# RWKV recurrence: the first blocks made by VectorE and turned ones copied by ScalarE, the state awaited in two halves, and three elementwise operations moved in the queues

**Profile.** One profiled execution on the slowest core, in us unless ns is written; L12 is line 12 of the kernel. 1 busy time (PEld: TensorE's weight loads), 2 busy tenths in 40 slices (PEclk: granted clock), 3 DMA queues, 4 the chain that ended last, 5 costly groups with the idle time before them and its releaser, 6 DMA issues.

```text
span 4149.0 us, 58823 instructions
## 1 busy us (share of the span) xinstructions
PE 3618.8 (87%) x25664; PEld 3006.3 (72%) x25664; DVE 1688.5 (41%) x2612; ACT 1477.6 (36%) x2442; POOL 942.3 (23%) x439
## 2 busy tenths in 40 slices
PE   6993569999969998877999999899777788999997
PEld 5883467776758888765888888678466667888885
DVE  2005434564246677655121213512377562111125
ACT  3114334455444545334221212423366433122122
POOL 3210024343400000043322213332000233222222
PEclk9995679899979999988999999899798889999998
DMA  3110022345431010031211112224422321111112
GB/s 123 61 46 8 0 76 86 112 128 157 135 109 54 33 64 33 23 127 56 66 51 46 51 48 75 86 102 155 172 92 88 111 71 66 46 51 46 51 56 86
DMA packets 135056, 316.44 MB, mean 76 GB/s; under 512 B 11504, under 2 KB 60912, under 8 KB 133648
## 3 DMA queue, kind: packets, MB, share of 16 engines
q1 hardware_dynamic: 134800, 312.69, 22.3%
HBM read 249.21 MB, written 63.44 MB: 75 GB/s over the span
## 4 chain that ended last, share of the span: by engine, by line
PE 74%; DVE 14%; ACT 8%; issue 2%; DMA 1%; POOL 1%; SPq 0%; DVEq 0%; ACTq 0%
PE psum L480 57%; PE psum L2217 5%; DVE arena_float L3245 2%; PE psum L2132 1%; PE psum L2341 1%; PE psum L3119 1%; DVE tmp L2748 1%; PE psum L3159 1%; ACT x_t L703 1%; PE psum L538 1%; DVE rena_float L523 1%; DVE x_t L666 1%; ACT arena_float L3195 1%; PE psum L1106 1%; ACT arena_float32r L412 1%
## 5 line engine op out<-in xcount | busy, mean ns | idle before, releaser
L480 PE MATMUL psum<-arena_float32r,arena_float32r 128*128 128x512 f32 x11328 | 2635.6, 395 | 108.9 <-POOL arena_float32r L419 46.0
L480 PEld LDWEIGHTS psum<-arena_float32r,arena_float32r 128*128 128x128 f32 x11328 | 2152.2, 191 | 583.7 <-POOL arena_float32r L419 49.9
L419 POOL TENSOR_TENSOR arena_float32r<-rena_float,arena_float32r 128x1024 fp32r<-128x1024 f32 x340 | 825.1, 2430 | 1677.3 <-ACT arena_float32r L412 1677.2
L412 ACT CAST arena_float32r<-rena_float 128x1024 fp32r<-128x1024 f32 x340 | 354.0, 1044 | 589.5 <-DMA rena_float<-in_w_down 298.7
L2748 DVE TENSOR_TENSOR tmp<-tmp 128x512 f32<-128x512 f32 x128 | 103.4, 839 | 508.5 <-ACT tmp L2735 508.5
L2217 PE MATMUL psum<-rena_float,rena_float 64*64 64x64 f32 x7168 | 242.6, 230 | 33.4 <-DVE rena_float L2263 19.0
L2217 PEld LDWEIGHTS psum<-rena_float,rena_float 64*64 64x64 f32 x7168 | 234.6, 145 | 45.7 <-DVE rena_float L2263 20.1
L2735 ACT ACTIVATE tmp<-psum 128x512 f32<-128x512 f32 x128 | 71.2, 595 | 467.3 <-PE psum L480 467.3
L2796 DVE TENSOR_TENSOR x_t<-x_t,psum 128x1024 f32<-128x1024 f32 (+1 forms) x64 | 61.0, 954 | 379.7 <-PE psum L480 379.7
L2316 POOL TENSOR_TENSOR rena_float<-rena_float,const 128x512 f32<-128x512 f32 x16 | 23.6, 1478 | 503.1 <-ACT rena_float L2185 503.1
L1595 DVE SCALAR_TENSOR_TENSOR rena_float<-x_t,vec,rena_float 128x511 f32<-128x511 f32 (+1 forms) x96 | 98.4, 1040 | 92.5 <-ACT rena_float L1588 92.5
(11 more groups left out here) (306 smaller groups left out, 3482.6 us busy)
## 6 DMA issues: line engine op xcount, KB each, us to landing
rena_float<-in_w_up SPq DMA_DIRECT2D x80, 512.0 KB, 3.4
rena_float<-in_w_down SPq DMA_DIRECT2D x80, 512.0 KB, 3.4
rena_float<-in_w_in SPq DMA_DIRECT2D x32, 512.0 KB, 3.5
queries<-x_t SPq DMA_DIRECT2D x8, 2048.0 KB, 6.5
ena_float<-queries SPq DMA_DIRECT2D x32, 512.0 KB, 4.0
rena_float<-in_w_kv SPq DMA_DIRECT2D x24, 512.0 KB, 3.5
x_t<-in_x_t SPq DMA_DIRECT2D x32, 256.0 KB, 6.2
rena_float<-in_w_out SPq DMA_DIRECT2D x16, 512.0 KB, 3.5
```

Source lines behind the costliest of these rows:

```text
L412: ac.do.copy(self.split(i)[0], self.whole(i)).then_inc(*self.high.mark(i))
L419: po.do.tensor_tensor(low, self.whole(i), high, ALU.subtract).then_inc(*self.low.mark(i))
L480: done = pe.do.matmul(out[:, half(h if self.h is None else n % 2)], part[:, kk, cols], x[:, kk, half(h)], start=first, stop=kk == self.kt ...
```

**Timings so far.**

- median of 3 runs: 4149.19 us (4147.51 to 4149.71)
- the profiled execution: 4151.07 us, its span 4149.0 us
- busy in the whole span: PE 3618.8 us, DVE 1688.5, ACT 1477.6, POOL 942.3
- mean granted clock of TensorE: 0.916
- products of the inverse, 64x64 (L2217, x7168): 242.6 us busy on PE
- elementwise products of the level masks (L2269, x80): 53.4 us busy on DVE
- GpSimd's product with the pair mask (L2316, x16): 23.6 us busy
- scan (L2030, x8): 2284 ns each, first start 1183.6 us, last 1633.8 us

**Task.**

```python
kk = k * k_k
kk = kk / jnp.maximum(jnp.sqrt(jnp.sum(kk * kk, axis=-1, keepdims=True)), 1e-12)
k = k * (1.0 + (a - 1.0) * k_a)
decay = jnp.exp(-jnp.exp(w))
# per token t, with a_in = -kk and b_in = kk * a
sa = jnp.einsum('bhij,bhj->bhi', S, a_t)
S = (S * w_t[:, :, None, :] + sa[..., None] * b_t[:, :, None, :]
     + v_t[..., None] * k_t[:, :, None, :])
y_t = jnp.einsum('bhij,bhj->bhi', S, r_t)
# then a norm per head, and the bonus
y = y + jnp.sum(r * k * r_k, axis=-1, keepdims=True) * v
```

**Modification.** GpSimd no longer multiplies the pair mask into a buffer of its own (`q_c`, gone). VectorE does both operations on the first blocks, in place in f, for both chunks in one step of the scores. TensorE turns f instead of the masked part, and ScalarE copies the turned f into g at the end of the scores stream, where VectorE added the unit blocks at the start of the inverse. The chain's products with the state wait for 8 heads at a time. `elementwise` of t + 2 is created in the chain of t, and its first step is taken at the last link, on ScalarE the squares, now straight from k; the scan moves from that first step to the next one, the scaled `kk` of ScalarE behind the square root, the new k, the norms and what follows two steps later, and one step of `finish` from link 5 to link 6.

```diff
--- before.py
+++ after.py
@@ -1908,7 +1908,6 @@
         self.l_c = [take(HALF) for _ in range(2)]
         self.fg_c = [take(T) for _ in range(2)]
         self.a_c = [take(HALF) for _ in range(2)]
-        self.q_c = [take(HALF) for _ in range(2)]
         self.inv, self.rhs, self.y_tok = take(T), take(T), k.tmp
         self.k_scale, self.rw_ = take(T), take(T)
 
@@ -1924,7 +1923,7 @@
         self.main = Slots(k, "main", [k.bank(b) for b in range(4, 8)])
         self.loaded, self.v_loaded, self.g_loaded = Sig(k, "wkv_in", 16), Sig(k, "wkv_v_in", 16), Sig(k, "wkv_g_in", 16)
         self.ew, self.ea = Sig(k, "wkv_prepared_v"), Sig(k, "wkv_prepared_s")
-        self.masked, self.inv_v, self.inv_p = Sig(k, "wkv_masked"), Sig(k, "wkv_inverse_v"), Sig(k, "wkv_level")
+        self.masked, self.inv_v = Sig(k, "wkv_masked"), Sig(k, "wkv_inverse_v")
         self.inv_s, self.rest_ready = Sig(k, "wkv_inverse_s"), Sig(k, "wkv_rest")
         self.chain_v, self.chain_s = Sig(k, "wkv_state"), Sig(k, "wkv_chain_s")
         self.out_v, self.out_s = Sig(k, "wkv_out_v"), Sig(k, "wkv_out_s")
@@ -1988,7 +1987,7 @@
 
     def elementwise_pe(self, pe, t):
         k, heads = self.k, self.k.cst("head_ones")
-        for _ in range(3):
+        for _ in range(4):
             yield
         bank = self.side.take(("norms", t))
         pe.wait_ge(*self.ea(("square", t)))
@@ -1997,6 +1996,7 @@
             done = pe.do.matmul(bank[:, 2 * j:2 * j + 2], self.t_[:, j * P:(j + 1) * P], heads[:, ::HEAD], start=True, stop=True,
                                 skip_group_check=True)
         done.then_inc(*k.mm.mark(("norms", t)))
+        yield
         yield
         yield
         for h in range(2):
@@ -2026,13 +2026,19 @@
         spread_w = lambda name: spread(k.cols(name, KT), P)
         ar4, bk4 = (v.rearrange("p (j w s) -> p j w s", w=2, s=C) for v in (self.ar[t % 2], self.bk))
         r_, k_, w_, v_, kk_, ec_, en_, t_ = self.r_, self.k_, self.w_, self.v_, self.kk_, self.ec_, self.en_, self.t_
+        yield
         ve.wait_ge(*self.loaded(("r", t)))
         ve.do.tensor_tensor_scan(ec_, k.reset, w_, 0.0, ALU.mult, ALU.add).then_inc(*ew.mark(("sum", t)))
-        yield
-        yield
+        for _ in range(4):
+            yield
         ve.wait_ge(*ea(("k_scale", t)))
+        ve.wait_ge(*ea(("kk0", t)))
         ve.do.tensor_tensor(k_, k_, self.k_scale, ALU.mult).then_inc(*ew.mark(("k", t)))
         yield
+        ve.wait_ge(*self.side.done(("norms", t)))
+        ve.do.tensor_scalar(self.norms, self.norms, 1e-12, None, ALU.max).then_inc(*ew.mark(("norms_max", t)))
+        ve.wait_ge(*ew(("norms_max", t)))
+        ve.do.reciprocal(self.norms, self.norms).then_inc(*ew.mark(("norms", t)))
         ve.wait_ge(*ea(("e2", t)))
         if t >= 2:
             ve.wait_ge(*k.mm(("rhs", t - 2, 1)))
@@ -2040,11 +2046,6 @@
         if t >= 2:
             ve.wait_ge(*self.state_done(t - 2, 1))
         ve.do.tensor_copy(self.dec[t % 2], chunks(ec_)[:, :, C - 1]).then_inc(*ew.mark(("dec", t)))
-        yield
-        ve.wait_ge(*self.side.done(("norms", t)))
-        ve.do.tensor_scalar(self.norms, self.norms, 1e-12, None, ALU.max).then_inc(*ew.mark(("norms_max", t)))
-        ve.wait_ge(*ew(("norms_max", t)))
-        ve.do.reciprocal(self.norms, self.norms).then_inc(*ew.mark(("norms", t)))
         yield
         ve.wait_ge(*ew(("k", t)))
         if t:
@@ -2081,14 +2082,11 @@
                                 pairs(v_)[:, 4 * h:4 * h + 4, :], ALU.mult).then_inc(*self.side.mark(("bonus", t, h)))
         yield
 
-    def by_feature(self, ac, out, of, scale, bias=None):
+    def by_feature(self, ac, func, out, of, scale, bias=None):
 
         for j in range(KT):
-            here = slice(j * P, (j + 1) * P)
-            if bias is None:
-                done = ac.do.activation(out[:, here], of[:, here], ACT.Copy, scale=self.k.col(scale, j))
-            else:
-                done = ac.do.activation(out[:, here], of[:, here], ACT.Identity, scale=self.k.col(scale, j), bias=bias[:, j:j + 1])
+            here, more = slice(j * P, (j + 1) * P), {} if bias is None else {"bias": bias[:, j:j + 1]}
+            done = ac.do.activation(out[:, here], of[:, here], func, scale=self.k.col(scale, j), **more)
         return done
 
     def elementwise_ac(self, ac, t):
@@ -2096,12 +2094,10 @@
         ac.wait_ge(*self.loaded(("r", t)))
         if t:
             ac.wait_ge(*self.side.done(("bonus", t - 1, 1)))
-        self.by_feature(ac, self.kk_, self.k_, "a_k_k_2").then_inc(*ea.mark(("kk0", t)))
-        ac.wait_ge(*ea(("kk0", t)))
-        ac.do.activation(self.t_, self.kk_, ACT.Square).then_inc(*ea.mark(("square", t)))
+        self.by_feature(ac, ACT.Square, self.t_, self.k_, "a_k_k_2").then_inc(*ea.mark(("square", t)))
         yield
         ac.wait_ge(*self.rest_ready("rest"))
-        self.by_feature(ac, self.k_scale, self.a_, "a_k_a_2", self.rest).then_inc(*ea.mark(("k_scale", t)))
+        self.by_feature(ac, ACT.Identity, self.k_scale, self.a_, "a_k_a_2", self.rest).then_inc(*ea.mark(("k_scale", t)))
         yield
         ac.wait_ge(*ew(("sum", t)))
         ac.do.activation(self.en_, self.ec_, ACT.Exp, scale=-1.0).then_inc(*ea.mark(("e0", t)))
@@ -2111,12 +2107,10 @@
         ac.wait_ge(*k.mm(("norms", t)))
         ac.do.activation(self.norms, self.side.view(("norms", t))[:, 0:HEADS_A], ACT.Sqrt).then_inc(*self.side.mark(("norms", t)))
         yield
-        self.by_feature(ac, self.rw_, self.r_, "a_r_k_2").then_inc(*ea.mark(("rw", t)))
+        self.by_feature(ac, ACT.Copy, self.kk_, self.k_, "a_k_k_2").then_inc(*ea.mark(("kk0", t)))
+        yield
+        self.by_feature(ac, ACT.Copy, self.rw_, self.r_, "a_r_k_2").then_inc(*ea.mark(("rw", t)))
         for _ in range(9):
-            yield
-
-    def nothing(self, eng, t):
-        for _ in range(13):
             yield
 
     def scores_pe(self, pe, t):
@@ -2167,9 +2161,9 @@
             yield
             if c:
                 self.first_blocks(ve, t, 0)
-            yield
-        yield
-        self.first_blocks(ve, t, 1)
+                self.first_blocks(ve, t, 1)
+            yield
+        yield
         yield
 
     def scores_ac(self, ac, t):
@@ -2200,6 +2194,11 @@
                     ac.wait_ge(*k.mm(("y", *divmod(n - 3, 2))))
                 ac.do.copy(self.hv(self.vu[n % 3], h)[C:P, :], self.main.view(("v_turned", t, h))[self.both[c], :]).then_inc(
                     *(self.main.mark(("v_turned", t, h)) if c else self.chain_s.mark(("v", t, h))))
+            if h:
+                for c in range(2):
+                    key = ("turned", "inverse", t, c)
+                    ac.wait_ge(*k.mm(key))
+                    ac.do.copy(self.fg_c[c][:, HALF:T], self.main.view(key)).then_inc(*self.main.mark(key))
             yield
 
 
@@ -2220,8 +2219,8 @@
 
     def turned_product(self, pe, t, c):
 
-        pe.wait_ge(*self.inv_p((t, c)))
-        self.product(pe, ("p", 0, t, c), tiles(self.q_c[c], C), repeat(self.k.cst("ident2", C), KT))
+        pe.wait_ge(*self.inv_v(("f", 0, t, c)))
+        self.product(pe, ("turned", "inverse", t, c), self.fgv(c)[0], repeat(self.k.cst("ident2", C), KT))
 
     def inverse_pe(self, pe, t, pump):
         av, lv = ([tiles(x[c], C) for c in range(2)] for x in (self.a_c, self.l_c))
@@ -2245,23 +2244,23 @@
         return self.inv_v(("f", 0, t, c)) if i == 0 else self.main.done(("z", i, t, c))
 
     def g_ready(self, i, t, c):
-        return self.main.done(("p", 0, t, c) if i == 0 else ("zt", i, t, c))
+        return self.main.done(("turned", "inverse", t, c) if i == 0 else ("zt", i, t, c))
 
     def first_blocks(self, ve, t, c):
-        ve.wait_ge(*self.inv_p((t, c)))
+        f, unit_blocks = self.fgv(c)[0], repeat(self.k.cst("ident2", C), KT)
+        ve.wait_ge(*self.main.done(("scores", t, c, 1, 1)))
         if t:
             ve.wait_ge(*self.inverse_done(t - 1, c))
             ve.wait_ge(*self.inv_s((t - 1, c)))
-        ve.do.tensor_tensor(self.fgv(c)[0], tiles(self.q_c[c], C), repeat(self.k.cst("ident2", C), KT), ALU.add).then_inc(
-            *self.inv_v.mark(("f", 0, t, c)))
+        ve.do.tensor_tensor(f, tiles(self.l_c[c], C), repeat(self.k.cst("pairs", C), KT), ALU.mult).then_inc(
+            *self.inv_v.mark(("pairs", t, c)))
+        ve.wait_ge(*self.inv_v(("pairs", t, c)))
+        ve.do.tensor_tensor(f, f, unit_blocks, ALU.add).then_inc(*self.inv_v.mark(("f", 0, t, c)))
 
     def inverse_ve(self, ve, t, pump):
-        k, v, unit_blocks = self.k, self.inv_v, repeat(self.k.cst("ident2", C), KT)
-        for c in range(2):
-            key = ("p", 0, t, c)
-            ve.wait_ge(*k.mm(key))
-            ve.do.tensor_tensor(self.fgv(c)[1], tiles(self.main.view(key), C), unit_blocks, ALU.add).then_inc(*self.main.mark(key))
-            pump()
+        k, v = self.k, self.inv_v
+        pump()
+        pump()
         for i in range(1, LEVELS):
             for c in range(2):
                 key = ("p", i, t, c)
```

(41 more changed lines are left out.)

**Outcome.** The edit hardly moved the run time (-0.37%).

The changed kernel takes 4133.48 us (median of 7 runs, 4131.89 to 4143.07), the kernel before on the same chip 4149.71 us. The ratio is 0.9963 with a 95% interval of 0.9951 to 0.9974: 16 us or 0.4% faster. The profiled execution of the changed kernel has a span of 4134.8 us, 14.2 less than the one before.

The account below looks back on a forecast made before the run. The prediction took TensorE to bound the recurrence, the only part the change acts in. State 7 plus start 11 minus end 8 gave 10 us off, 4139 us, 8 times in 10 between 4118 and 4154.

Parts of the forecast that it names:

- The wait for the state: State products of a chunk: awaiting eight heads first lets them begin one bank earlier, 7 us off.
- The start: Start of each inverse: first 64 products at 2.08 instead of 3.68 us, 1.6 us a turn, 11 us off.
- The clock: Start of each inverse: if the shorter pause keeps TensorE's clock up, 20 us more come off.
- The end: End of the inverse: TensorE waits for VectorE's late bonus product, about 1 us a turn, plus 8 us.
- First blocks: nothing: First blocks on VectorE: a multiplication more per chunk and an addition saved, no change in time.

**Why the prediction was right on the time and wrong in its steps.**

The forecast was 4139 us, 10 us faster, in a range of 4118 to 4154; measured were 4133.5 us, 16 us faster. Direction and range held, the sum did not come about as it said.

**The main cause.** What set the start of a turn was the queue of VectorE ahead of its first level masks. TensorE gets from the last product of a chain to the first products with a masked block in 3.16 us instead of 9.90. Two things had stood ahead of those masks: the turned blocks, now copied by ScalarE, and the new k, for which VectorE stood idle 4.56 us until ScalarE had made its factor, and which now comes in the next level. From the end of the last product of a chain to the first mask it is 9.0 us in the kernel before and 2.4 after; with the elementwise steps put back at their old places it is 9.3, with the turned blocks copied by VectorE again 4.4. So moving the new k is the larger part, and ScalarE's copies shorten nothing until it has moved. In the recurrence, 10.5 of the 13.7 us gained were lost with the elementwise steps put back, and 6.8 with the copies put back. Both runs lie apart from the changed kernel (ratios 0.9993 and 0.9985 against 0.9963).

**The wait for the state, "7 us off".** This step missed in its cause. TensorE waited 7.7 us for the state before. With only GpSimd's product moved to VectorE that was 4.5 us; in the changed kernel with the whole state awaited it was 5.1, and with halves 2.8 are left, for ScalarE's copy out of the output bank, which ends almost at the same time. So halves are worth 0.37 us a turn (65.93 against 65.56), and a decay product that took 1.06 us beside GpSimd and takes 0.42 now is worth 0.64. The two make up the 1.0 us by which the chain got shorter in the turn looked at; over seven turns that is about the 7 us forecast, but for the larger part by luck.

**The start, "the idle time moves more than it shrinks, and the clock probably falls as before".** Half of this was right: the turned blocks were early, and TensorE's wait moved behind the first 64 products. Its length was wrong, 2.6 us forecast and 1.15 measured. I took the normalising product at its 2.32 us of before, but 1.1 us of these were GpSimd's product beside it; alone it takes 1.23. The clock was wrong too: 1.00 where it had been 0.66 to 0.83. And the largest part was left out: in the trace of before VectorE stood idle for the new k with the masks behind it. In five of seven turns TensorE showed at most 1.5 us of that as a wait, because it was busy meanwhile at the low clock with the first products and the norms; in a turn of before with these at the higher clock it waited 2.99 us for the masks. I put 1.6 us a turn on the start, and it was 6.7, of which 3.57 us are the norms product that moved out of it and takes 1.95 us further on. The whole turn became 4.3 us shorter.

**The clock, "20 us more if the shorter pause keeps it up".** The clock stayed up, and the 20 us did not come on top. Where the kernel before was given work to fill its pause (0.79 us left of 2.8), the first 64 products ran at 2.4 GHz, but TensorE then waited 2.99 us for the masks, and the mean turn went only from 69.0 to 68.7 us; the kernel took 4152.2 us against 4147.6, by a loss in its last turn. The trace of before shows the same without any edit: in one turn the first 64 products took 2.08 us, and the masked ones still began 9.8 us after the chain, as in five others (9.8 or 9.9 us) in which the first products took longer, up to 3.68 us. In this place the low clock was hidden behind VectorE. It is not hidden once the opening is short. With VectorE copying the turned blocks again, four turns with the same pause of 3.15 or 3.16 us took 66.06 us at a granted clock of 1.00, 67.5 twice at 0.91 and 68.5 at 0.83, against 65.56 in the changed kernel: 5.4 of the 7.4 us that these turns lost go with the clock, which the first 128 products show alone (4.02 us at the higher clock, 5.50 and 6.49 otherwise). With a GpSimd product added that stretched the scan, TensorE paused 2.2 us in each steady turn of the changed kernel: three of these turns took 65.6 us at a granted clock of 1.00, the fourth 69.8 at 0.74. So ScalarE's copies pay mostly by the clock that they keep up. What share of the rest of the gain is clock stays open: no run held the clock alone fixed.

**The end, "1 us a turn" for the late bonus.** The mechanism was right and the size too small: 1.68 us in each of the later turns, 4.2 and 2.0 in two early ones, plus 1.0 us in the second level, where the decayed r now stands ahead of the additions to g. In the third turn that wait was 3.4 us, 2.6 of them behind the new k, for which VectorE stood idle 3.69 us. So the first three turns became 3.5 us longer together, which the prediction did not have, and the last four 17.2 us shorter. The rest of the inverse grew by 3.4 us in the turn looked at, 2.0 of them the norms product, which moved there from the opening.

**"First blocks: nothing".** This missed the other engine. GpSimd's product slowed a decay product of VectorE by 0.64 us in each chain, on the way to the second chunk, and the normalising product by 1.1 us, which was covered before, but would have stood ahead of the masks after the change. With only that product moved to VectorE in the kernel before, the ratio was 0.9988 (0.9979 to 0.9998), 2.6 us less in the recurrence. The Trainium skill, page "SBUF — State Buffer", section "Who interferes with whom", says that a VectorE instruction with two inputs in SBUF and a GpSimd instruction that reads SBUF exclude each other, and the one that comes first blocks the other. By that rule the trace agrees: 2.32 against 1.23 us, 1.06 against 0.42, and where VectorE came first by 0.05 us it was GpSimd's product that took 2.31 us instead of 1.27.

**Luck.** The forecast of 10 us off came near the 16 measured because misses cancelled: a start that gave far more than forecast stood against an end and three first turns that cost more.

The moved scan kept its place: in both traces it stands in VectorE's queue behind the last decay product of the chain and ahead of the masks. No run moved it alone.

**What to carry to other kernels.**

Where an engine seems to wait for one releaser, walk its releaser's queue as well: an operation that waits for a third engine can stand ahead of the releaser, and does not show while the first engine is still busy, at a low clock above all. Removing the one of two such operations that is ready first gives nothing (9.3 us to the first mask against 9.0 here), and the trace then shows the same distance with another name on the wait. Compare turns of one execution with each other as well: here they told the price of the clock from that of the pause. Before counting an operation at its measured length, look at what GpSimd does in the same microsecond, since that part of the length goes with GpSimd's work.

**What the runs showed of the hardware that was not expected.**

A scan of VectorE (128x1024, both inputs in SBUF) is held up by a GpSimd product like a plain product: 3.36 instead of 2.28 us.

TensorE's granted clock does not follow from the length of the last pause alone. In one kernel, after the same work and pauses of 2.2 us, it stayed at 1.00 in three turns and fell in one (0.74 over the 20 us after the scan), and there the turn was 4.2 us longer. In another, after pauses of 3.15 or 3.16 us, it stayed at 1.00 in two turns and fell in three (0.91, 0.91 and 0.83).
